# The second mixer of a hybrid decoder step: its step-size chain, late x, readings, state sum and gating put in another order

## The diff under test

In `ssm_project` a convolution is put after every few operations of the step-size chain, the sample column takes its last tap and the sum of the older rows in one VectorE operation a tile, and the work for the sample decay moves to later tiles. At the start of the scan the transposes of x and B come ahead of those of the sample rows, in three banks, and late x is multiplied straight from the PSUM bank, an eighth at a time, before the first gaps. In the steps each group's reading follows that group's outer product, and all come before the outcome; `end_state` comes ahead of `gaps`, with its scaling split off. The skip term and the gate move from `ssm_out` into the steps (the samples' part behind them), with the squares on ScalarE and their sums on GpSimd. `ssm_out` begins with the sums over partitions.

```diff
-                    if m == 8:
+                    if m == 25:
...
-                    inc("conv_read", last)
-                    if u % 4 == 3:
-                        dve.wait_ge(sem("conv_read"), u + 1)
-                        if u == 3:
-                            dve.wait_ge(sem("term_made"), 3)
-                        q = slice(u - 3, u + 1)
-                        inc("conv_made", dve.tensor_tensor(c[:, q, SEQ:T], c[:, q, SEQ:T], term[:, 0, q, :], ALU.add))
+                    if u == 0:
+                        dve.wait_ge(sem("term_made"), 4)
+                    inc("conv_read", dve.scalar_tensor_tensor(to[:, SEQ:T], got[:, SEQ:T], tap(TAPS - 1),
+                                                              term[:, 0, u, :], ALU.mult, ALU.add))
...
-                ratio, square, series = (xdt[0:ROWS, n, :] for n in range(3))
+                ratio, series = xdt[0:ROWS, 0, :], xdt[0:ROWS, 1, :]
+                square = spread[0][0:ROWS, 0:T]
                 dve.wait_ge(sem("size_exp"), 2)
                 dve.tensor_scalar(ratio[:, 0:SEQ], u_prompt, 2.0, None, ALU.add)
                 link(dve.tensor_scalar(ratio[:, SEQ:T], u_sample, 2.0, None, ALU.add))
+                conv(2)
                 link(dve.reciprocal(ratio, ratio))
+                conv(3)
                 dve.tensor_tensor(ratio[:, 0:SEQ], ratio[:, 0:SEQ], u_prompt, ALU.mult)
                 link(dve.tensor_tensor(ratio[:, SEQ:T], ratio[:, SEQ:T], u_sample, ALU.mult))
+                conv(4)
                 link(dve.tensor_tensor(square, ratio, ratio, ALU.mult))
+                conv(5)
                 link(dve.tensor_scalar(series, square, 1.0 / 17, None, ALU.mult))
                 for n in range(15, 1, -2):
                     link(dve.scalar_tensor_tensor(series, series, 1.0 / n, square, ALU.add, ALU.mult))
+                    if n % 4 == 3:
+                        conv(6 + (15 - n) // 4)
                 link(dve.scalar_tensor_tensor(series, series, 1.0, ratio, ALU.add, ALU.mult))
                 link(dve.tensor_scalar(log_a, log_a, 0.0, None, ALU.max))
+                conv(10)
                 link(dve.scalar_tensor_tensor(dt, series, 2.0, log_a, ALU.mult, ALU.add))
                 inc("dt_made", dve.tensor_scalar(log_a, dt, heads[:, 2:3], -1.0, ALU.mult, ALU.mult))
+                conv(11)
                 dve.wait_ge(sem("dt_made"), 1)
                 inc("log_made", dve.tensor_tensor_scan(log_sum, scan, log_a[:, 0:SEQ], 0.0, ALU.mult, ALU.add))
-                conv(2)
-                conv(3)
-                dve.wait_ge(sem("a_made"), 1)
-                inc("a_placed", dve.tensor_tensor(
-                    a_diagonal, a[0:HEADS].unsqueeze(2).broadcast_to((HEADS, DEC, HEADS)),
-                    core.ident[0:HEADS, 0:HEADS].unsqueeze(1).broadcast_to((HEADS, DEC, HEADS)), ALU.mult))
-                conv(4)
-                conv(5)
+                conv(12)
...
+                conv(17)
+                conv(18)
+                dve.wait_ge(sem("a_made"), 1)
+                inc("a_placed", dve.tensor_tensor(
+                    a_diagonal, a[0:HEADS].unsqueeze(2).broadcast_to((HEADS, DEC, HEADS)),
+                    core.ident[0:HEADS, 0:HEADS].unsqueeze(1).broadcast_to((HEADS, DEC, HEADS)), ALU.mult))
+                for u in range(19, CONV_TILES):
...
+        job_bank = lambda n: (y_bank, wide, reading)[n % 3]
...
+                for n, (dst, half, q, src, at) in enumerate(jobs):
+                    if n >= 3:
+                        pe.wait_ge(sem("late_made"), n - 2)
+                    for i in range(4):
+                        last = pe.transpose(job_bank(n)[:, i * P:(i + 1) * P], src[:, at + i, halves[half]], core.ident)
+                    inc("tok_turned", last)
+                    if n == 3:
+                        for half in range(HALVES):
+                            for g in range(GROUPS):
+                                last = pe.matmul(row_banks[half][:, g * P:(g + 1) * P], c[:, 16 + g, halves[half]],
+                                                 c[:, 20 + g, halves[half]], start=True, stop=True)
+                        inc("cb_made", last)
...
+                def spread(b, g):
+                    n = GROUPS * b + g
                     if n >= 2:
-                        pe.wait_ge(sem("tok_copied"), n - 1)
-                    for i in range(4):
-                        last = pe.transpose((y_bank, wide)[n % 2][:, i * P:(i + 1) * P], src[:, at + i, halves[half]],
-                                            core.ident)
-                    inc("tok_turned", last)
-
-                def spread(b):
-                    for g in range(GROUPS):
-                        n = GROUPS * b + g
-                        if n >= 2:
-                            pe.wait_ge(sem("updated"), n - 1)
-                        if g == 0:
-                            pe.wait_ge(sem("b_masked"), b + 1)
-                        inc("outer_made", pe.matmul(outer[g % 2][:, :], b_masked[:, b % 2, g * P:(g + 1) * P],
-                                                    x_stack[:, g * 512:(g + 1) * 512], start=True, stop=True))
-
-                def outputs(b):
-                    pe.wait_ge(sem("updated"), GROUPS * (b + 1))
-                    if b == 0:
-                        pe.wait_ge(sem("c_masked"), 1)
-                    for g in range(GROUPS):
-                        last = pe.matmul(reading[0:GROUPS * DEC, :], c_mask[:, g, b, :],
-                                         states[:, b % SSM_SLOTS, g * 512:(g + 1) * 512],
-                                         start=b == 0 and g == 0, stop=b == DEC - 1 and g == GROUPS - 1,
-                                         skip_group_check=True)
-                    inc("token_out", last)
+                        pe.wait_ge(sem("updated"), n - 1)
+                    if g == 0:
+                        pe.wait_ge(sem("b_masked"), b + 1)
+                    inc("outer_made", pe.matmul(outer[g % 2][:, :], b_masked[:, b % 2, g * P:(g + 1) * P],
+                                                x_stack[:, g * 512:(g + 1) * 512], start=True, stop=True))
+
+                def outputs(b, g):
+                    pe.wait_ge(sem("updated"), GROUPS * b + g + 1)
+                    last = pe.matmul(reading[0:GROUPS * DEC, :], c_mask[:, g, b, :],
+                                     states[:, b % SSM_SLOTS, g * 512:(g + 1) * 512],
+                                     start=b == 0 and g == 0, stop=b == DEC - 1 and g == GROUPS - 1,
+                                     skip_group_check=True)
+                    if g == GROUPS - 1:
+                        inc("token_out", last)
...
-                    if n + 1 < DEC:
-                        spread(n + 1)
+                    for group in range(GROUPS):
+                        if n + 1 < DEC:
+                            spread(n + 1, group)
+                        outputs(n, group)
                     outcome(n)
-                    outputs(n)
...
+                def square(g):
+                    at = slice(4 * g, 4 * g + 4)
+                    act.wait_ge(sem("gated"), g + 1)
+                    inc("squared", act.activation(squares[:, at, 0:SEQ], y[:, at, 0:SEQ], ACT.Square))
...
+                def add_up(g):
+                    at = 4 * g
+                    pool.wait_ge(sem("squared"), g + 1)
+                    inc("paired", pool.tensor_tensor(squares[:, at:at + 2, 0:SEQ], squares[:, at:at + 2, 0:SEQ],
+                                                     squares[:, at + 2:at + 4, 0:SEQ], ALU.add))
+                    pool.wait_ge(sem("paired"), g + 1)
+                    inc("summed", pool.tensor_tensor(squares[:, at, 0:SEQ], squares[:, at, 0:SEQ],
+                                                     squares[:, at + 1, 0:SEQ], ALU.add))
...
+                def scale_state(g):
+                    heads = state[:, g * 512:(g + 1) * 512].rearrange("p (h v) -> p h v", h=8)
+                    inc("end_scaled", dve.tensor_tensor(
+                        heads, heads, last_end[:, 8 * g:8 * g + 8].unsqueeze(2).broadcast_to((P, 8, 64)), ALU.mult))
+
                 def end_state(g):
                     s = state[:, g * 512:(g + 1) * 512]
-                    heads = s.rearrange("p (h v) -> p h v", h=8)
-                    inc("end_scaled", dve.tensor_tensor(
-                        heads, heads, last_end[:, 8 * g:8 * g + 8].unsqueeze(2).broadcast_to((P, 8, 64)), ALU.mult))
                     dve.wait_ge(sem("end_scaled"), g + 1)
                     dve.wait_ge(sem("state_added"), 2 * g + 2)
                     inc("state_ended", dve.tensor_tensor(s, wide[:, :], s, ALU.add))
+
+                def gate(g):
+                    at = slice(4 * g, 4 * g + 4)
+                    dve.wait_ge(sem("y_copied"), 2 * g + 2)
+                    for i in range(4 * g, 4 * g + 4):
```

(176 more changed lines are left out.)

46 lines of the change are left out of this document (18 added, 28 removed).

## The computation

```python
HEADS, HEAD_DIM, GROUPS, STATE = 32, 64, 4, 128      # SSM; D_MODEL 1024, 256 prompt tokens, 8 samples of one token

def chunked_ssd(x, bm, cm, log_a, s0):
    c = math.gcd(x.shape[1], CHUNK)
    mask = causal_mask(c)[None, :, :, None, None]

    def step(s, inp):
        xc, bc, cc, ac = inp
        acum = jnp.cumsum(ac, axis=1)
        lmat = masked_decay(acum[:, :, None] - acum[:, None, :], mask)
        cb = jnp.einsum('btgn,bsgn->btsg', cc, bc)
        y = jnp.einsum('btsgr,bsgrp->btgrp', cb[..., None] * lmat, xc)
        y = y + jnp.einsum('btgn,bgrpn->btgrp', cc, s) * jnp.exp(acum)[..., None]
        a_end = acum[:, -1]
        s = s * jnp.exp(a_end)[..., None, None] + jnp.einsum(
            'bsgn,bsgrp->bgrpn', bc, xc * jnp.exp(a_end[:, None] - acum)[..., None])
        return s, y

    s_fin, y = lax.scan(step, s0, tuple(to_chunks(t, c) for t in (x, bm, cm, log_a)))
    return from_chunks(y), s_fin

def mamba2_mixer(p, conv_buf, s0, conv_w, conv_b, dt_bias, a_log, d_skip, norm_w):
    b, l, _ = p.shape
    p = p.astype(F32)
    z, xbc, dt = jnp.split(p, [SSM_INNER, SSM_INNER + CONV_DIM], axis=-1)
    xpad = jnp.concatenate([conv_buf.astype(F32), xbc], axis=1)
    conv = conv_b + xpad[:, 0:l] * conv_w[0]
    for j in range(1, CONV_WIDTH):
        conv = conv + xpad[:, j:j + l] * conv_w[j]
    xbc = jax.nn.silu(conv)
    new_buf = xpad[:, -(CONV_WIDTH - 1):]
    xs, bm, cm = jnp.split(xbc, [SSM_INNER, SSM_INNER + SSM_GROUPS * SSM_STATE], axis=-1)
    xs = xs.reshape(b, l, SSM_GROUPS, SSM_HPG, SSM_HEAD_DIM)
    bm = bm.reshape(b, l, SSM_GROUPS, SSM_STATE)
    cm = cm.reshape(b, l, SSM_GROUPS, SSM_STATE)
    dt = jax.nn.softplus(dt + dt_bias).reshape(b, l, SSM_GROUPS, SSM_HPG)
    log_a = dt * (-jnp.exp(a_log.astype(F32))).reshape(SSM_GROUPS, SSM_HPG)
    s0 = s0.astype(F32).reshape(b, SSM_GROUPS, SSM_HPG, SSM_HEAD_DIM, SSM_STATE)
    y, s_fin = chunked_ssd(xs * dt[..., None], bm, cm, log_a, s0)
    y = y + xs * d_skip.reshape(SSM_GROUPS, SSM_HPG, 1)
    y = y.reshape(b, l, SSM_INNER) * jax.nn.silu(z)
    yg = y.reshape(b, l, SSM_GROUPS, SSM_INNER // SSM_GROUPS)
    yg = yg * lax.rsqrt(jnp.mean(yg * yg, axis=-1, keepdims=True) + RMS_EPS)
    out = yg.reshape(b, l, SSM_INNER) * norm_w
    return out, new_buf, s_fin.reshape(b, SSM_HEADS, SSM_HEAD_DIM, SSM_STATE)

# run_trunk, two layers
for i in range(DEPTH):
    h = rms_norm(x, w['norm_mix'][i])
    # i = 0: RWKV-7 beside HGRN2; i = 1:
    proj = h @ w['ssm_w_in'][j]
    o_c, cb, sc = mamba2_mixer(proj, st_conv[j], st_ssm[j], ...)
    mix = o_c.astype(x.dtype) @ w['ssm_w_out'][j]
    x = x + mix
    x = x + peer_ffn(rms_norm(x, w['norm_ffn'][i]), ...)
y = rms_norm(x, w['norm_final'])
```

## Where the time went without the edit

| what | value |
|---|---|
| times of three runs | 2650.86, 2670.3, 2671.84 us |
| profiled execution, its own time | 2650.25 us |
| its span | 2648.4 us |
| TensorE matmul, VectorE, ScalarE, GpSimd busy | 89%, 65%, 42%, 64% of the span |
| second mixer, from the first projected tile to the last output product | about 1395 to 1754 us |
| one projection tile on TensorE, undisturbed (starts at 1453.69 and 1456.59 us) | 2.90 us |
| TensorE busy and granted clock, 1420 to 1440 us | 13.02 of 20 us, 0.74 |
| the same, 1620 to 1640 us (steps) | 17.92 of 20 us, 0.68 |
| the same, 1680 to 1700 us (ahead of the output projection) | 3.11 of 20 us, 0.50 |
| VectorE busy, 1680 to 1700 us | 17.72 of 20 us |

### One profiled run, no edit

One profiled execution on the slowest core, in us unless ns is written; L12 is line 12 of the kernel. 1 busy time (PEld: TensorE's weight loads), 2 busy tenths in 40 slices (PEclk: granted clock), 3 DMA queues, 4 the chain that ended last, 5 costly groups with the idle time before them and its releaser, 6 DMA issues. The chain is left out here.

```text
span 2648.4 us, 46518 instructions
## 1 busy us (share of the span) xinstructions
PE 2350.9 (89%) x19032; PEld 2246.2 (85%) x19032; DVE 1730.3 (65%) x2750; ACT 1105.7 (42%) x1870; POOL 1683.9 (64%) x721
## 2 busy tenths in 40 slices
PE   6958734799999999999977967579999999999998
PEld 5938634799999999999977943379999999999998
DVE  4854275279567727888868355626956782788887
ACT  4501112345555444444434531334555544444443
POOL 5703012668766688888865843566876668888885
PEclk9968966899999999999998987789999999999999
DMA  4400010345444455555543533234544445555553
GB/s 157 153 32 1 5 64 5 136 139 183 158 144 144 145 178 181 183 182 179 182 134 112 183 142 131 74 138 141 180 163 145 144 144 174 181 180 183 181 179 127
DMA packets 101651, 369.69 MB, mean 140 GB/s; under 512 B 15328, under 2 KB 15680, under 8 KB 98112
## 3 DMA queue, kind: packets, MB, share of 16 engines
q1 hardware_dynamic: 101440, 366.71, 41.0%
HBM read 352.08 MB, written 14.58 MB: 138 GB/s over the span
## 5 line engine op out<-in xcount | busy, mean ns | idle before, releaser
L263 POOL TENSOR_TENSOR weights_halves<-weights_raw,weights_halves 128x1024 fp32r<-128x1024 f32 x638 | 1541.4, 2419 | 541.6 <-ACT weights_halves L255 541.3
L255 ACT CAST weights_halves<-weights_raw 128x1024 fp32r<-128x1024 f32 x638 | 669.5, 1051 | 940.3 <-PE peer L284 487.1
L768 DVE TENSOR_TENSOR gated<-acts,gated 128x264 fp32r<-128x264 f32 x256 | 615.2, 2404 | 127.6 <-ACT gated L658 127.6
L284 PE MATMUL peer<-ffn_in_hi,weights_halves 128*128 128x264 f32 x4608 | 646.5, 288 | 19.5 <-PEq L151 19.5
L284 PEld LDWEIGHTS peer<-ffn_in_hi,weights_halves 128*128 128x128 f32 x4608 | 589.7, 189 | 23.6 <-issue 23.6
L272 PE MATMUL peer<-gated,weights_halves 128*128 128x264 f32 x2048 | 583.2, 285 | 0.0
L270 PE MATMUL peer<-gated,weights_halves 128*128 128x264 f32 x2048 | 581.2, 284 | 0.0
L271 PE MATMUL peer<-gated,weights_halves 128*128 128x264 f32 x2048 | 579.8, 283 | 0.0
L271 PEld LDWEIGHTS peer<-gated,weights_halves 128*128 128x128 f32 x2048 | 385.8, 188 | 0.0
L270 PEld LDWEIGHTS peer<-gated,weights_halves 128*128 128x128 f32 x2048 | 385.4, 188 | 0.0
L272 PEld LDWEIGHTS peer<-gated,weights_halves 128*128 128x128 f32 x2048 | 384.3, 188 | 0.0
(11 more groups left out here) (455 smaller groups left out, 2483.7 us busy)
## 6 DMA issues: line engine op xcount, KB each, us to landing
weights_raw<-in_up SPq DMA_DIRECT2D x256, 512.0 KB, 3.5
weights_raw<-in_down SPq DMA_DIRECT2D x256, 512.0 KB, 3.5
weights_raw<-in_ssm_w_in SPq DMA_DIRECT2D x40, 512.0 KB, 3.5
weights_raw<-in_w_q SPq DMA_DIRECT2D x32, 512.0 KB, 3.5
weights_raw<-in_ab_w_in SPq DMA_DIRECT2D x30, 512.0 KB, 3.5
weights_raw<-in_ssm_w_out SPq DMA_DIRECT2D x16, 512.0 KB, 3.5
states<-in_ssm_in SPq DMA_DIRECT2D x8, 1024.0 KB, 4.9
ssm_sample<-states SPq DMA_DIRECT2D x8, 1024.0 KB, 3.9
```

The source lines that it names most:

```text
L255: act.copy(self.halves[:, 0, slot, :], self.raw[:, slot, :]).then_inc(self.hi_made, 1)
L263: pool.tensor_tensor(self.halves[:, 1, slot, :], self.raw[:, slot, :], self.halves[:, 0, slot, :].bitcast(F32), ALU.subtract).then_inc(sel ...
L284: ins = pe.matmul(out, self.halves[:, half, n % RING, at], both[side], start=start and half == 0 and side == 0 and k == 0, stop=stop and h ...
L768: core.gated_lo.inc(dve.tensor_tensor(a_lo[:, j % RING, :], acts[:, j, :], a_hi[:, j % RING, :].bitcast(F32), ALU.subtract))
```

## On the chip

Change in run time: -0.93%.

The median fell from 2671.92 to 2647.61 us (16 runs each): a ratio of 0.9907, with a 95% interval of 0.989 to 0.9924. That is 24.3 us, where the forecast added up 39. Of both kernels a few runs are 16 to 21 us shorter than the rest; by the traces this arises ahead of the second mixer, whose first product starts at 1395.48 us in the profile before (a run of the shorter kind) and at 1416.05 us in the one after.

The account below looks back on a forecast made before the run. The prediction took the second mixer to be bounded by TensorE waiting in turn for VectorE and GpSimd. Gains of 13, 6, 10 and 10 us, about 39 from 2650 to 2670, gave 2611 to 2631; it predicted 2626 us, between 2605 and 2646.

Parts of the forecast that it names:

- Projection: Second mixer's projection: with the step-size chain spread among the convolutions, five PSUM banks just keep TensorE running; 13 us back.
- Start of the scan: Between first and second gaps: late x's two multiplications, 2.28 and 5.25 us, hide beside the transposes; 6 us gained.
- Output: Last step to first output product: three groups gated beforehand make it 25 us instead of 35; 10 us gained.
- Steps: Scan steps: readings fill update waits, state sum precedes gaps, gating adds 3 to 5 us; 2.5 us a pair, 10 gained.
- case for the other side: Gating and GpSimd sums stretch pairs by what readings save, the chain still stalls TensorE, run falls high: 2675 us.

## Review

### Why the prediction was wrong

The kernel got faster by 24.3 us (median 2671.92 to 2647.61 us), where 39 us and a time of 2626 us were forecast. Three of the four parts forecast came within 2 us of what they were to give, 31.1 us in the traces with what follows the first output product, and the fourth, the steps of the scan, took 8.4 back. The main cause of the gain is the projection, 13.7 us. The main cause of the miss is the place of two small sums in GpSimd's order of work, 18.3 us of the steps. A smaller part of the miss is the start that was reckoned from: 2626 came from runs of 2650 to 2670 us, and with 39 us off the median of 2671.92 it would have been 2633.

- *Projection, 13 us forecast.* Right: 13.74. The chain of small VectorE operations had kept the convolutions from emptying the PSUM banks, and TensorE stopped for 6.98 and 2.87 us; spread between the convolutions it leaves one stop of 0.47 us. TensorE's matmuls there are also busy for 125.60 us instead of 130.04, at a granted clock of 0.98 instead of 0.93; stops and busy time together make the 13.74. With the chain alone put back together the projection took 139.91 us instead of 127.17, and the kernel 2656.75 us.
- *Start of the scan, 6 us forecast.* Right: 7.06. The two multiplications for late x (x times the decay left to the end of its half), 2.28 and 5.25 us, stood between the first and the second group of subtractions that make the decays; they are hidden beside the transposes now. This is read from the traces; no run took it apart.
- *Output, 10 us forecast for the way from the last step to the first output product, by gating three groups beforehand.* Near: 8.43. With all gating put back behind the steps this stretch took 37.77 us instead of 25.36, which is more than the 33.79 before. The gating moved ahead is thus worth more than the forecast, 12.4 us, and some 4 us of it are lost again: the last wait of TensorE for the low halves grew from 10.84 to 14.48 us. All four means come ahead of all scaling now, which may be the reason; no run took that apart. Behind the first product 1.84 us more were gained, for which the forecast had no term: the kernel before stops there once for 1.45 us, for a weight tile to be split.
- *Steps, 10 us gained by the forecast.* This failed: they took 8.4 us more. The forecast weighed readings between the outer products and an earlier state sum against the gating on VectorE, 2.5 us a pair of steps in all, and put the sums of squares that GpSimd takes with the gating at nothing, without a reason. As work they are little: 1.27 and 0.73 us a group. But they stood ahead of the decay of the next sample state, and their input came at the end of a chain: gating, state sum, TensorE's state product, ScalarE's exponential, squares. GpSimd sat idle for 10.67 us in front of them with the decay ready behind, VectorE then waited 7.04 us for the decay in three of the four pairs, and TensorE 3.14 us and more for VectorE. With the sums alone moved behind the decay the steps took 90.08 us, 9.9 less than before the change, and the kernel 2627.98 us. With the squares alone moved ahead the wait fell to 3.59 us and the kernel to 2632.64. So the 10 us of the forecast were there, and the order lost 18.3. That 2627.98 lies 2 us from the 2626 forecast is partly luck, as the start that was reckoned from was low.
- *Inside that term*, the state sum was to come earlier, ahead of the subtractions for the next decays, with gating ahead of it instead. TensorE's wait for it, 3.57 us a pair before, got no shorter by that: 3.40 to 3.75 us as the change has it, 4.51 with the sums moved, and 1.78 only where no gating stands ahead of it in the loop.

The Trainium skill, page "PSUM — Partial Sum Buffer", section "Engine vs sequencer instructions", says that ScalarE, VectorE and GpSimd queues are strict FIFO, first in, first out. The traces agree: the decay that was ready did not pass the sums that were not, for 10.67 us.

The steps can now be counted in parts: 99.94 us before; 79.83 with alternating readings and the state sum ahead, but no gating in them; 90.08 with gating and well-placed sums; 108.37 as the change has it. The gating in the steps costs 10.2 us there and saves 12.4 ahead of the output: in the best order tried it is worth about 2 us of the mixer (315.53 against 317.47 us, one trace each), and as the change places it, it costs 16 (333.60 against 317.47).

The forecast's case for the other side, 2675 us, had named the GpSimd sums, at a price at which they and the gating only ate up what the readings save, and with a stalling projection besides. The measured time lies 1.6 us above the upper end of the range, 2646.

### What to carry to other kernels

When work is moved into a loop, follow each of its parts to the engine that takes it, and look at what stands behind it there: here 2 us of work on an engine with room held it for 10.67 us, because its input came late and the loop needed what stood next in that engine's order. Put such work behind what the loop waits for, where its input has long been made. When nearly all stages land near their forecast and the whole does not, count the stages from a common start: the one that misses shows there, and not in the total.

### What the runs showed of the hardware

In the steps a short stop of TensorE costs more than its length, through the clock. In the 3 us ahead of the changed kernel's stop of 3.40 us the granted clock was 1.00. The view by stretch of one pair in the changed kernel, behind its stop of 3.40 us, behind that of 3.14 us, and later (length, then busy time of TensorE's matmuls, weight loads, VectorE, ScalarE, GpSimd, granted clock, DMA):

```profile
1589.50:1597.00 7.50, 7.42 (x12) 1.93 (x12) 2.68 (x9) 3.10 (x4) 3.29 (x3) 0.50 0.05 20
1600.10:1605.20 5.10, 5.10 (x6) 0.90 (x6) 1.89 (x3) 0.72 (x1) 5.07 (x2) 0.50 0.07 29
1607.70:1614.30 6.60, 6.60 (x31) 2.15 (x29) 4.76 (x12) 1.06 (x1) 2.36 (x1) 1.00 0.45 179
```

The granted clock is 0.50 behind both stops, the lower of the two levels (1.2 of 2.4 GHz), and 1.00 later. A reading (the product that reads one group of a sample state out) takes 1.92 us at the one and 1.04 at the other, as its rows in the timeline of TensorE show:

```profile
1603.36 1.92 PE L2171 MATMUL scan<-states,c_mask 128*32 128x512 f32 x2
...
1608.13 1.04 PE L2171 MATMUL scan<-states,c_mask 128*32 128x512 f32 x2
```

With GpSimd's sums behind the decay there is one stop in the pair, of 4.51 us; the granted clock is 0.50 in the first 3.00 us behind it, and 0.97 in the next 6.40:

```profile
1589.80:1592.80 3.00, 2.99 (x8) 1.34 (x8) 2.71 (x9) 0.45 (x1) 0.00 (x0) 0.50 0.00 0
1592.80:1599.20 6.40, 6.40 (x29) 2.01 (x29) 2.77 (x4) 3.37 (x5) 5.16 (x4) 0.97 0.08 32
```

With the gating behind the steps the stop in the pair is 1.78 us, and the clock behind it still falls, to 0.50 from 1609.0 to 1610.1 us. Over all steps the same matmuls are busy for 75.81 us with the sums behind the decay instead of 85.57: of the 18.3 us that the order cost, 9.8 are a slower TensorE and only the rest is time in which it stood. The forecast names the granted clock for the projection alone; its sum has no term for it in the steps.
